# Placing every in-between stage of a two-layer decoder trunk by a table, with fused mask-and-maximum passes and a single expert lookup

## The chip, the cores and the metric

The program runs on the 8 NeuronCores of one Trainium2 chip. Each core computes 64 of the 512 output tokens and needs nothing from the others: it recomputes the earlier tokens that its own ones depend on. The metric is device time of the slowest core, in microseconds (us). Cores 0 to 3 are one die and cores 4 to 7 the other.

## The reference, cut to what matters

```python
def reference(x, ...):                                   # x: (1, 512, 1024) float32
    for i in range(2):
        mix = diff_attention(x, ...) if i == 0 else swa_attention(x, ...)
        x = layer_norm(DN_ALPHA * x + mix, ln1_g[i], ln1_b[i])
        x = layer_norm(DN_ALPHA * x + peer(x, ...), ln2_g[i], ln2_b[i])
    return x

def peer(x, w_query, sub_keys, u_emb, v_emb):            # 16384 experts, 8 heads, 16 of them per head
    q = (xb @ w_query).reshape(Tb, 8, 2, 64)
    sc = einsum('thcd,hcnd->thcn', q, sub_keys)          # 128 scores for each half key
    s1, i1 = top_k(sc[:, :, 0], 16);  s2, i2 = top_k(sc[:, :, 1], 16)
    cand = (s1[..., :, None] + s2[..., None, :]).reshape(Tb, 8, 256)
    cidx = (i1[..., :, None] * 128 + i2[..., None, :]).reshape(Tb, 8, 256)
    top_s, pos = top_k(cand, 16)
    eidx = take_along_axis(cidx, pos)                    # the expert lookup
    g = softmax(top_s)
    hval = gelu(einsum('thkd,td->thk', u_emb[eidx], xb)) # one u row of 1024 for each expert
    return einsum('thk,thkd->td', g * hval, v_emb[eidx]) # and one v row of 1024

def one_block(qi, bi):                                   # inside diff_attention
    s = einsum('bqhpd,bkhpd->bhpqk', qi, k) * d ** -0.5
    s = where(kpos <= qpos, s, -inf)
    p = softmax(s);  a = p[:, :, 0] - lam * p[:, :, 1]
    return einsum('bhqk,bkhe->bqhe', a, v)
```

Of the expert layer each token needs 8 x 16 = 128 rows of u and 128 rows of v, 4 KB each, read from HBM at places that only the routing knows.

## The kernel before

**Tiling.** A core's expert work is cut into 8 blocks of 32 tokens (`BLOCKS`): six in the first layer (192 tokens, numbered 0 to 5) and two in the second (its own 64 tokens, blocks 6 and 7). The 128 partitions hold 32 tokens times 4 quarters of heads, so a block takes 32 steps (`STEPS` = 2 heads per quarter x 16 experts) and the program 256. In each step GpSimd (POOL) gathers one u row and one v row for each of the 128 partitions (L533, 1 MB) into one of `RING` = 6 slots. VectorE (DVE) then multiplies u by the tokens and sums (`dot`, L1331). ScalarE (ACT) applies gelu and the gate and spreads the weight over a diagonal (`weigh`, L1067 and L1071). TensorE (PE) adds the weighted v rows up in PSUM (`sum_experts`, L737).

**The loop through the ring.** The gather of step s+6 goes into the slot of step s and so waits for PE to have finished step s. That is the only bound on how far gathers run ahead, with one exception: the first gather of each half block (16 steps, one head of each quarter) waits for `idx_ready`, the expert numbers that DVE works out.

**The stages between the steps.** Everything else of both layers (attention of the next tokens, norms, query products, routing) is cut into stages that stand between the steps. Each engine runs its list in order: step k, then the stages that `plan(engine, m)` has put behind step k of block m, then step k+1. A stage that waits for another engine therefore holds every later step on its own engine. In the kernel before, `plan` puts the lists together from formulas: `late_units` and `unit_plan` for the attention units of the first layer (numbered s, two for each block), `first_norm_plan` for the norm and the query product, `route_plan` for the routing, `first_tile_plan` and `own_block_plan` for the second layer. Table loads of ScalarE stand where its function changes.

**Routing.** `route(m, stage)` on DVE has 6 parts for each of the two half blocks. Part 0 takes the 16 best of each half's 128 scores, part 1 the 16 best of their 256 sums. Part 2 turns positions into two ranks, parts 3 and 4 look up the expert numbers for the first and the second half key (compare with 0..15, multiply by the number, sum over 16, each over 256 elements), and part 4 ends in `idx_ready`. Part 5 makes the gates, for which `weigh` waits. For the first half block of the program, `route_first` does the same for 8 experts at a time, so that the first gather can start early.

**Masks and maxima.** `maxima(s)` takes the scores of one attention unit from PSUM (two maps of 384 or 512 keys): it adds the padding mask to both (L1361), adds the causal mask on 128 columns (L1364), takes the negative maximum (L1366) and scales it (L1367). ScalarE then forms exp(0.125 x + bias) in `exps`.

**Where the second layer hangs.** Blocks 6 and 7 need their tokens' sums of the first layer, then a norm, keys, values and queries, the window attention, another norm and the query product. Only then comes routing, and only then can the first gather of the block be issued. All of that stands between 32 steps of the block before.

## Time and profile before

Three runs took 1072.66 us in the median (1069.92 to 1081.89). The profiled execution took 1078.8 us; the span of its slowest core, core 1, was 1077.0 us, and the other cores' spans lay between 1061.7 and 1073.1 us (core 0, the neighbour of core 1: 1065.1 us).

| what | value |
|---|---|
| median of the runs | 1072.66 us |
| profiled execution, and the span of its slowest core | 1078.8 us, 1077.0 us |
| PE busy | 552.0 us (51%) |
| DVE busy | 659.2 us (61%) |
| ACT busy | 431.4 us (40%) |
| POOL busy | 295.1 us (27%), 256 gathers |
| moved by DMA | 312.34 MB, of it 268.45 MB by the gathers |
| chain that ended last, largest lines | gathers 32%, `dot` 8%, `sum_experts` 6% |

How to read it: no engine is busy for more than two thirds of the span, and the chain of waits names the transfers as its largest member. The strip of 40 slices says where the DMA engines were busy (each digit is a tenth, 9 is 90% or more), and the line below it the GB/s of each slice. A table of stretches gives the same for any stretch in exact shares.

### The profile page before, as it was taken

How to read it: one execution, taken by the hardware profiler on the slowest of the kernel's cores; microseconds unless marked ns; L12 is line 12 of the kernel's file. 1: busy time of each engine (PE TensorE's matmuls, PEld its weight loads, DVE VectorE, ACT ScalarE, POOL GpSimd, SP SyncE). 2: the span in 40 equal slices, each digit the busy share in tenths (PEclk: the TensorE clock that was granted, in tenths of full speed). 3: DMA queues.
4: the chain of work that ended last, by engine and by line, in shares of the span. 5: the costliest groups of instructions: out<-in, count | busy, mean ns of one | idle time of the engine just before them, and what ended most of it. 6: DMA issues, size and time to landing. Idle time of an engine off the chain costs nothing.

```text
span 1077.0 us, 13675 instructions; the slowest of 8 cores (1061.7 to 1077.0 us)
## 1 busy us (share of the span) xinstructions
PE 552.0 (51%) x4994; PEld 267.0 (25%) x4994; DVE 659.2 (61%) x1597; ACT 431.4 (40%) x1019; POOL 295.1 (27%) x263
## 2 busy tenths in 40 slices
PE   4898963356335555446345113373566356733332
PEld 3786741112112112113112000030333023310000
DVE  3656236666687786886476125864665875678344
ACT  3665324354536536455325112152433343343222
POOL 0000002332323343233223114334423332233440
PEclk9899985567566666567566555565666666665555
DMA  6449602999699999999999999999999899889994
GB/s 186 145 133 291 205 30 78 314 334 330 232 305 338 301 337 332 321 343 303 340 327 341 318 335 337 340 335 331 341 335 310 309 324 344 280 293 324 339 340 200
DMA packets 45475, 312.34 MB, mean 290 GB/s; under 512 B 5464, under 2 KB 6360, under 8 KB 11488
## 3 DMA queue, kind: packets, MB, share of 16 engines
q0 software_dynamic: 36864, 268.45, 74.3%
q1 hardware_dynamic: 8544, 43.02, 12.9%
q8 instruction: 39, 0.64, 0.2%
q14 instruction: 28, 0.23, 0.1%
HBM read 311.19 MB, written 0.26 MB: 289 GB/s over the span
## 4 chain that ended last, share of the span: by engine, by line
DMA 34%; PE 25%; DVE 25%; ACT 11%; issue 4%; POOL 1%; SPq 0%; POOLq 0%; ACTq 0%; DVEq 0%
DMA ring<-in_pk_uv,ew_eidx 32%; DVE ring L1331 8%; PE accA L737 6%; DMA da_w<-in_da_w 3%; ACT ew_by_token L1099 2%; ACT ew_gelu L1067 2%; ACT ew_diag L1071 1%; PE accB L691 1%; PE cb L651 1%; PE cb L858 1%; DVE ew_stats L1411 1%; PE cb L869 1%; ACT L1067 1%; POOL ring L533 1%; ACT L963 1%
## 5 line engine op out<-in xcount | busy, mean ns | idle before, releaser
L533 POOL DMA_INDIRECT ring<-in_pk_uv,ew_eidx x256 | 294.3, 1149 | 757.9 <-PE accA L737 562.0
L737 PE MATMUL accA<-ring,ew_diag 128*32 128x256 f32 x2048 | 247.4, 574 | 463.9 <-ACT ew_diag L1071 460.4
L1331 DVE SCALAR_TENSOR_TENSOR ring<-ring,ew_xrep 128x1024 f32<-128x1024 f32 x256 | 310.0, 1223 | 212.8 <-DMA ring<-in_pk_uv,ew_eidx 211.0
L1067 ACT ACTIVATE ew_gelu<-sel,ew_h 128x32 f32<-128x32 f32 x256 | 81.8, 320 | 424.4 <-DVE ring L1331 420.1
L737 PEld LDWEIGHTS accA<-ring,ew_diag 128*32 128x32 f32 x2048 | 53.9, 134 | 628.0 <-ACT ew_diag L1071 578.4
L1071 ACT ACTIVATE ew_diag<-ew_gelu,ew_gates 128x32 f32<-128x32 f32 x256 | 82.3, 321 | 9.2
L1339 DVE TENSOR_TENSOR da_whl<-da_w,da_whl 128x1024 fp32r<-128x1024 f32 x24 | 29.3, 1221 | 20.5 <-ACT da_whl L937 20.5
L1099 ACT ACTIVATE ew_by_token<-cb 32x256 f32<-32x256 f32 x48 | 18.0, 375 | 44.5 <-PE cb L651 17.9
L937 ACT ACTIVATE da_whl<-da_w 128x1024 fp32r<-128x1024 f32 x24 | 25.3, 1059 | 25.3 <-DMA da_w<-in_da_w 25.0
L1067 ACT ACT_TABLE_LOAD x27 | 34.6, 1283 | 0.5
L691 PE MATMUL accB<-ew_wq,ew_xTb 128*32 128x256 f32 x384 | 32.6, 500 | 0.5 <-ACT ew_xTb L1021 0.5
L570 PE MATMUL accA<-da_xh,da_whl 128*128 128x512 f32 (+1 forms) x64 | 23.7, 370 | 17.4 <-DVE da_xl L1522 13.8
L651 PE MATMUL cb<-da_wo,da_oT 128*32 128x256 f32 x384 | 28.6, 461 | 0.4 <-ACT da_oT L1003 0.4
L1405 DVE SCALAR_TENSOR_TENSOR ew_xB<-ew_xB,ew_by_token 32x1024 f32<-32x1024 f32 x8 | 9.7, 1213 | 23.4 <-ACT ew_by_token L1099 23.4
L571 PE MATMUL accA<-da_xl,da_whl 128*128 128x512 f32 (+1 forms) x64 | 23.1, 361 | 0.0
L572 PE MATMUL accA<-da_xh,da_whl 128*128 128x512 f32 (+1 forms) x64 | 22.9, 358 | 0.0
L1213 DVE MAX8 ew_top<-ew_sc 128x8 f32<-128x128 f32 x32 | 7.8, 284 | 24.5 <-ACT ew_sc L1042 24.5
L570 PE MATMUL accB<-da_xh,da_whl 128*128 128x512 f32 (+1 forms) x64 | 21.4, 335 | 0.3 <-DVE da_whl L1339 0.3
L572 PE MATMUL accB<-da_xh,da_whl 128*128 128x512 f32 (+1 forms) x64 | 21.2, 332 | 0.0
L571 PE MATMUL accB<-da_xl,da_whl 128*128 128x512 f32 (+1 forms) x64 | 21.2, 332 | 0.0
L1331 DVE DVE_READ_ACCUMULATOR ring<-ring,ew_xrep 128x1 f32 x256 | 20.8, 81 | 0.0
L1361 DVE TENSOR_TENSOR cb<-cb,da_pad 128x1024 f32<-128x1024 f32 (+1 forms) x12 | 13.7, 1141 | 11.5 <-PE cb L611 11.5
(232 smaller groups left out, 998.1 us busy)
## 6 DMA issues: line engine op xcount, KB each, us to landing
da_w<-in_da_w SPq DMA_DIRECT2D x24, 512.0 KB, 4.9
ew_sw_w<-in_sw_w SPq DMA_DIRECT2D x1, 5120.0 KB, 24.8
da_wo<-in_da_w_o SPq DMA_DIRECT2D x4, 1024.0 KB, 9.8
ring<-in_pk_uv,ew_eidx POOLq DMA_INDIRECT x256
ew_wo<-in_sw_w_o SPq DMA_DIRECT2D x1, 4096.0 KB, 39.3
ew_wq<-in_pk_wq SPq DMA_DIRECT2D x1, 4096.0 KB, 45.8
ew_wq<-in_pk_wq SPq DMA_DIRECT2D x1, 3072.0 KB, 13.4
da_x_stage<-in_x_t SPq DMA_DIRECT2D x4, 512.0 KB, 9.7
```

What stands on the lines that cost most here:

```text
L533: pool.indirect_dma_start(out=ring[s % RING], out_offset=None, in_=a[f"pk_uv{int(m >= BLOCKS0)}"], in_offset=bass.IndirectOffsetOnAxis(ap= ...
L570: pe.matmul(part, whl[:, slot, 0, cols], xh[:, c, toks], start=(c == 0), stop=False)
L571: pe.matmul(part, whl[:, slot, 0, cols], xl[:, c, toks], start=False, stop=False)
L572: last = pe.matmul(part, whl[:, slot, 1, cols], xh[:, c, toks], start=False, stop=(c == C - 1))
L651: last = pe.matmul(bank[quad], oT0[:, c], wo[:, c, cols], start=(c == 0), stop=(c == HEADS - 1))
L691: last = pe.matmul(accB[quad, 1, 0:D // QUARTERS], xTb[:, c], wq[:, c, cols], start=(c == 0), stop=(c == C - 1))
L737: pe.matmul(accA[quad, m % 2, 0:D // QUARTERS], diag[:, s % 4], ring[s % RING][:, D:][:, cols], start=(k == 0), stop=(k == STEPS - 1)).the ...
L1067: act.activation(spread[:, s % 4], sel[:], ACT.Gelu, scale=h[:, m % 2, at]).then_inc(gelu_done, 1)
L1071: act.activation(diag[:, s % 4], spread[:, s % 4], ACT.Copy, scale=gates[:, m % 2].rearrange("p a b -> p (a b)")[:, at]).then_inc(diag_rea ...
L1099: last = act.activation(by_token[part, cols], bank[quad, 0:D // QUARTERS], ACT.Copy)
L1331: dve.scalar_tensor_tensor(out=u, in0=u, scalar=1.0, in1=xrep[:, b], op0=ALU.mult, op1=ALU.mult, accum_out=h[:, b, k:k + 1]).then_inc(dot_ ...
L1339: dve.tensor_tensor(whl[:, g % SLOTS, 1], w[:, g % W_RING], whl[:, g % SLOTS, 0].bitcast(F32), ALU.subtract).then_inc(wl_ready, 1)
```

## The change

1. `BETWEEN`, a table of three dictionaries (PE, ACT, DVE), takes the place of all the formulas but that for the last norm. Its keys are step numbers of the whole program (0 to 255), its values the stages behind that step. The stages are the same as before and are, on each engine, in much the same order; most stand behind another step than before. The lists of POOL and of the queue of SP, and the steps themselves, stay.
2. `maxima`: the causal mask is added first. Then one instruction for each of the two maps adds the padding mask, multiplies by -0.125, writes back and keeps the minimum. `exps` takes the scores with scale -1.
3. `route`: 5 parts in place of 6. One lookup over 2 x 256 elements serves both half keys, and `route_first` looks up 2 x 128 elements at once.

```diff
+BETWEEN = {
+    "pe": {
+        0: [("turn_exps0", 3), ("values", 3), ("turn_out", 2)], 1: [("turn_out", 3), ("scores", 4)], 6: [("mix", 1)],
...
+        20: [("route", 1)], 22: [("turn_out", 4), ("turn_out", 5)], 32: [("scores", 6)], 33: [("mix", 2)],
...
+    "dve": {
...
+        22: [("head_moment", 2)], 23: [("route", 1, 0), ("route", 1, 1), ("head_norm", 2), ("route", 1, 2)],
+        25: [("route", 1, 3)], 27: [("route", 1, 4)], 28: [("route", 1, 5)], 30: [("route", 1, 6)],
...
+        186: [("route", 6, 1), ("route", 6, 2), ("route", 6, 3)], 189: [("route", 6, 4)],
...
+        218: [("route", 7, 0), ("route", 7, 1), ("route", 7, 2), ("route", 7, 3)], 226: [("route", 7, 4)],
...
-        ROUTE_PARTS = 6
...
+        ROUTE_PARTS = 5
...
-            return {k: [stage for part in parts for stage in part.get(k, [])] for k in range(STEPS)}
+            return {k: BETWEEN[engine].get(m * STEPS + k, ()) for k in range(STEPS)}
...
-                act.wait_ge(nmax0_ready, s + 1)
+                act.wait_ge(nmax0_ready, 2 * (s + 1))
...
-                                          scale=SCALE, accum_out=rsum0[:, s % 2, r:r + 1])
+                                          scale=-1.0, accum_out=rsum0[:, s % 2, r:r + 1])
...
-                elif part < 5:
-
-                    eq, half = cand[:, hh], part - 3
-                    own.link(dve.tensor_tensor(eq, rank[:, half].unsqueeze(2).broadcast_to([P, K, K]),
-                                               iota_rank[:].unsqueeze(1).broadcast_to([P, K, K]), ALU.is_equal))
-                    own.link(dve.tensor_tensor(eq, eq, idf[:, half, hh].unsqueeze(1).broadcast_to([P, K, K]),
+                elif part == 3:
+
+                    own.link(dve.tensor_tensor(equal, rank[:].unsqueeze(3).broadcast_to([P, 2, K, K]),
+                                               iota_rank[:].unsqueeze(1).unsqueeze(1).broadcast_to([P, 2, K, K]),
+                                               ALU.is_equal))
+                    own.link(dve.tensor_tensor(equal, equal, idf[:, :, hh].unsqueeze(2).broadcast_to([P, 2, K, K]),
                                                ALU.mult))
-                    own.link(dve.tensor_reduce(eij[:, half], eq, AX.X, ALU.add))
-                    if half == 0:
-                        return
+                    own.link(dve.tensor_reduce(eij[:], equal, AX.X, ALU.add))
...
-                own.link(dve.tensor_tensor(cb[:, 0:2, 0:L], cb[:, 0:2, 0:L],
-                                           pad[:, 0:L].unsqueeze(1).broadcast_to([P, 2, L]), ALU.add))
...
-                own.link(dve.tensor_reduce(nmax0[:, s % 2], cb[:, 0:2, 0:L], AX.X, ALU.max, negate=True))
-                dve.tensor_scalar(nmax0[:, s % 2], nmax0[:, s % 2], SCALE, None, ALU.mult).then_inc(nmax0_ready, 1)
+                for r in range(2):
+                    dve.tensor_tensor_reduce(out=cb[:, r, 0:L], in0=cb[:, r, 0:L], in1=pad[:, 0:L], scale=-SCALE,
+                                             scalar=-NEG, op0=ALU.add, op1=ALU.min,
+                                             accum_out=nmax0[:, s % 2, r:r + 1]).then_inc(nmax0_ready, 1)
```

The step behind which DVE puts out the expert numbers, for the half blocks after the first, and the last step that PE must have finished before the first gather of that half block finds its slot free:

| gathers from step | free slot after | numbers before | numbers now |
|---|---|---|---|
| 16 | 10 | 4 | 6 |
| 32 | 26 | 30 | 25 |
| 48 | 42 | 36 | 37 |
| 64 | 58 | 52 | 55 |
| 80 | 74 | 58 | 58 |
| 96, 112 | 90, 106 | 76, 82 | 79, 84 |
| 128, 144 | 122, 138 | 104, 110 | 105, 111 |
| 160, 176 | 154, 170 | 136, 142 | 134, 150 |
| 192 | 186 | 188 | 186 |
| 208 | 202 | 195 | 198 |
| 224 | 218 | 220 | 218 |
| 240 | 234 | 227 | 236 |

The gates of the first half of block 7, for which ScalarE waits in step 224, stood behind step 220 and stand behind step 226 now.

DVE at the end of block 0, steps 28 to 31, before (L1331 is a step's dot, L1213 to L1225 the 16 best, L1258 to L1262 a lookup, L1272 the expert numbers of gather 32, L1401 the head norm of block 2):

```order
L1331 SCALAR_TENSOR_TENSOR ring,ew_h<-ring,ew_xrep 128x1024 [waits ew_got5,ew_dve_step]
L1399 RECIPROCAL da_rstd<-da_rms 128x2 [waits ew_rms_ready]
...
L1258 TENSOR_TENSOR ew_scratch<-ew_rank,iota_rank 128x256 [waits ew_dve_step]
L1260 TENSOR_TENSOR ew_scratch<-ew_scratch,ew_idf 128x256 [waits ew_dve_step]
L1262 TENSOR_REDUCE ew_eij<-ew_scratch 128x16 [waits ew_dve_step]
L1331 SCALAR_TENSOR_TENSOR ring,ew_h<-ring,ew_xrep 128x1024 [waits ew_got0,ew_dve_step]
L1258 TENSOR_TENSOR ew_scratch<-ew_rank,iota_rank 128x256
L1260 TENSOR_TENSOR ew_scratch<-ew_scratch,ew_idf 128x256 [waits ew_dve_step]
L1262 TENSOR_REDUCE ew_eij<-ew_scratch 128x16 [waits ew_dve_step]
L1265 SCALAR_TENSOR_TENSOR ew_eidf<-ew_eij 128x16 [waits ew_dve_step]
L1272 CAST ew_eidx<-ew_eidf 128x16 [waits ew_dve_step]
```

The first dot here is that of step 29 and the second that of step 30, so the numbers follow the dot of step 30. The same place now, from the dot of step 23 (L1333 is the dot):

```order
L1333 SCALAR_TENSOR_TENSOR ring,ew_h<-ring,ew_xrep 128x1024 [waits ew_got5]
L1218 MAX ew_top<-ew_sc 128x8 [waits ew_sc_out]
...
L1259 CAST ew_rank<-ew_half_u 128x32 [waits ew_dve_step]
L1333 SCALAR_TENSOR_TENSOR ring,ew_h<-ring,ew_xrep 128x1024 [waits ew_got0,ew_dve_step]
L1333 SCALAR_TENSOR_TENSOR ring,ew_h<-ring,ew_xrep 128x1024 [waits ew_got1]
L1262 TENSOR_TENSOR ew_scratch<-ew_rank,iota_rank 128x512
L1265 TENSOR_TENSOR ew_scratch<-ew_scratch,ew_idf 128x512 [waits ew_dve_step]
L1267 TENSOR_REDUCE ew_eij<-ew_scratch 128x32 [waits ew_dve_step]
L1268 SCALAR_TENSOR_TENSOR ew_eidf<-ew_eij 128x16 [waits ew_dve_step]
L1275 CAST ew_eidx<-ew_eidf 128x16 [waits ew_dve_step]
```

The numbers of gather 32 now follow the dot of step 25, five steps earlier, with one lookup of 512 elements.

DVE ahead of gather 224, the first of block 7, before (from the dot of step 219):

```order
L1331 SCALAR_TENSOR_TENSOR ring,ew_h<-ring,ew_xrep 128x1024 [waits ew_got3,ew_dve_step]
L1247 TENSOR_TENSOR ew_shifted<-ew_tops 128x16
...
L1262 TENSOR_REDUCE ew_eij<-ew_scratch 128x16 [waits ew_dve_step]
L1331 SCALAR_TENSOR_TENSOR ring,ew_h<-ring,ew_xrep 128x1024 [waits ew_got4,ew_dve_step]
...
L1272 CAST ew_eidx<-ew_eidf 128x16 [waits ew_got3,ew_got2,ew_got4,ew_got1,ew_got5,ew_got0,ew_dve_step]
```

and now, from the dot of step 218 (all that stands between it and the expert numbers is routing):

```order
L1333 SCALAR_TENSOR_TENSOR ring,ew_h<-ring,ew_xrep 128x1024 [waits ew_got2]
L1218 MAX ew_top<-ew_sc 128x8 [waits ew_sc_out]
...
L1267 TENSOR_REDUCE ew_eij<-ew_scratch 128x32 [waits ew_dve_step]
L1268 SCALAR_TENSOR_TENSOR ew_eidf<-ew_eij 128x16 [waits ew_dve_step]
L1275 CAST ew_eidx<-ew_eidf 128x16 [waits ew_got3,ew_got2,ew_got4,ew_got1,ew_got5,ew_got0,ew_dve_step]
```

The dots of steps 219 and 220 now come after the numbers, not before them. Block 6 is alike, with the dots of 187 and 188.

## Rows read from the trace of the kernel before

**Rows 1.** The page: DMA busy tenths and GB/s in 40 slices, core 1.

```profile
DMA  6449602999699999999999999999999899889994
GB/s 186 145 133 291 205 30 78 314 334 330 232 305 338 301 337 332 321 343 303 340 327 341 318 335 337 340 335 331 341 335 310 309 324 344 280 293 324 339 340 200
```

**Rows 2.** Stretches, core 1: us, engines' busy us (count), PE clock, DMA share, GB/s.

```profile
181.00:281.00 100.00, 46.95 (x533) 17.60 (x533) 67.77 (x168) 48.77 (x112) 33.00 (x30) 0.62 0.99 323
281.00:295.00 14.00, 5.11 (x34) 1.17 (x34) 9.84 (x33) 3.36 (x12) 4.48 (x4) 0.50 0.37 137
...
850.00:870.00 20.00, 5.41 (x40) 1.04 (x40) 16.88 (x53) 7.22 (x18) 7.11 (x7) 0.50 0.86 281
...
910.00:930.00 20.00, 14.70 (x125) 6.83 (x124) 8.77 (x15) 6.48 (x16) 4.83 (x5) 0.67 0.77 262
...
960.00:965.00 5.00, 1.08 (x8) 0.20 (x8) 4.63 (x19) 1.19 (x5) 2.13 (x2) 0.50 0.42 108
...
1000.00:1050.00 50.00, 17.29 (x128) 3.21 (x128) 19.79 (x32) 10.61 (x33) 22.02 (x17) 0.50 0.99 339
1050.00:1064.00 14.00, 5.88 (x48) 1.21 (x48) 6.20 (x11) 3.53 (x11) 2.34 (x2) 0.50 0.90 377
```

**Rows 3.** Stretches, core 0: us, POOL busy (count), PE clock, DMA share, GB/s.

```profile
270.00:300.00 30.00, 7.83 (x7) 0.54 0.74 266
840.00:980.00 140.00, 46.02 (x44) 0.61 0.93 318
1000.00:1030.00 30.00, 15.20 (x10) 0.50 0.99 340
```

**Rows 4.** The same of core 1.

```profile
270.00:300.00 30.00, 9.12 (x9) 0.58 0.70 238
840.00:980.00 140.00, 44.14 (x43) 0.61 0.91 310
```

**Rows 5.** Timeline of POOL, core 1: start us, us, instruction, idle before it.

```profile
272.99 0.94 POOL L533 DMA_INDIRECT ring<-in_pk_uv,ew_eidx  x1 [0.89 <-PE accA L737]
289.56 1.67 POOL L533 DMA_INDIRECT ring<-in_pk_uv,ew_eidx  x1 [15.63 <-PE accA L737]
...
852.77 0.94 POOL L533 DMA_INDIRECT ring<-in_pk_uv,ew_eidx  x1 [10.37 <-PE accA L737]
...
962.60 0.93 POOL L533 DMA_INDIRECT ring<-in_pk_uv,ew_eidx  x1 [9.78 <-PE accA L737]
```

**Rows 6.** Timeline of DVE, core 1: gathers 32 and 192 ahead.

```profile
289.11 0.17 DVE L1272 CAST ew_eidx<-ew_eidf 128x16 uint32<-128x16 f32 x1
...
839.86 0.49 DVE L1213 MAX8 ew_top<-ew_sc 128x8 f32<-128x128 f32 x2 [3.33 <-ACT ew_sc L1042]
...
842.34 1.23 DVE L1331 SCALAR_TENSOR_TENSOR ring<-ring,ew_xrep 128x1024 f32<-128x1024 f32 x1
...
846.40 1.23 DVE L1331 SCALAR_TENSOR_TENSOR ring<-ring,ew_xrep 128x1024 f32<-128x1024 f32 x1
...
849.50 1.23 DVE L1331 SCALAR_TENSOR_TENSOR ring<-ring,ew_xrep 128x1024 f32<-128x1024 f32 x1
...
852.32 0.17 DVE L1272 CAST ew_eidx<-ew_eidf 128x16 uint32<-128x16 f32 x1
```

**Rows 7.** Groups of DVE by form: us busy, mean ns | idle before.

```profile
L1258 DVE TENSOR_TENSOR ew_scratch<-ew_rank,iota_rank 128x256 f32<-128x256 f32 x30 | 12.7, 424 | 0.2
...
L1361 DVE TENSOR_TENSOR cb<-cb,da_pad 128x1024 f32<-128x1024 f32 x8 | 9.8, 1231 | 9.1 <-PE cb L611 9.0
L1366 DVE TENSOR_REDUCE da_nmax<-cb 128x2 f32<-128x1024 f32 x8 | 9.8, 1224 | 0.3
L1376 DVE SCALAR_TENSOR_TENSOR da_E<-da_E,da_ratio 128x512 f32<-128x512 f32 x8 | 6.0, 752 | 0.3
...
L1311 DVE TENSOR_TENSOR ew_scratch<-ew_rank,iota_rank 128x128 f32<-128x128 f32 x4 | 1.2, 292 | 0.1
```

199 lines of the change are left out of this document (106 added, 93 removed).

## The prediction

> **What bounds the kernel now.** I read the page first. The strip of 40 slices [rows 1] shows the DMA engines at 90% or more from the eighth slice to the last but one, but for a 6 in the eleventh slice and a few 8s near the end; the rate dips there too, to 232, 280 and 293 GB/s. All 256 gathers lie in that part, and no compute engine is busy for two thirds of the span. So transfers are the bound, and a stage costs something only where it keeps DMA from having a gather to work on.
>
> The table of stretches then says where that is so [rows 2]. In the plain stretch 1000 to 1050 us, where only steps run, the share is 0.99 at 339 GB/s. 17 gathers are issued there, so one takes about 50/16.2 = 3.1 us (16.2 is 339 GB/s x 50 us over 1.05 MB). Four stretches fall short of it. Between 281 and 295 us the share is 0.37, which is 0.63 x 14 = **8.8 us** without work. Between 850 and 870 it is 0.86 (2.8 us), between 910 and 930 0.77 (4.6 us), between 960 and 965 0.42 (2.9 us).
>
> POOL's timeline names three of these gaps [rows 5]. After the gather at 272.99 us nothing is issued for 15.63 us, before the one at 852.77 for 10.37 us, before the one at 962.60 for 9.78 us. The profile puts these waits down to PE, since PE's semaphore is among those waited for. The rows of DVE show the real end of the first two: the expert numbers are written at 289.11 us, and the gather starts at 289.56; they are written at 852.32, and it starts at 852.77 [rows 5, 6]. These are gathers 32, 192 and 224, the ones of which the kernel's formulas give the numbers 4, 2 and 2 steps after the slot is free. All other half blocks have them 6 steps early or more. The fourth gap, 910 to 930 us, is another thing: there PE is held up by the window attention's chain and frees no slots.
>
> **The stall at gather 32.** The numbers move from behind step 30 to behind step 25. Five steps of 3.1 us and a shorter lookup (below) put them some 16 us earlier, at about 273 us, when gather 31 was issued at 272.99 [rows 5]. The free slot (step 26) then decides, and the gap of 8.8 us has no cause left. What must hold for it is that the chain ahead (attention output, norm, queries, scores) also gets done 5 steps sooner. DVE is busy for 67.77 of the 100 us before it, ACT for 48.77 and PE for 46.95 [rows 2], so there is room. This work is not new, only packed tighter: PE now has values, turn and scores behind steps 0 and 1 and waits there for ACT and DVE. That hold costs nothing while the ring covers it. Six slots of 3.1 us are 18.5 us, and a step's own way through DVE, ACT and PE uses some 4 of it. If that cover is gone, the price is whatever exceeds about 14 us.
>
> How much of 8.8 us does the program gain? The neighbour counts here. Core 0 and core 1 move 340 and 339 GB/s in the plain stretch, 679 together, and core 1 reaches 377 in the last 14 us, when core 0 comes to its end [rows 2, 3]. So a core that idles leaves rate to the other. Between 270 and 300 us the two moved 266 + 238 = 504 GB/s [rows 3, 4]: 1 - 504/679 = 26% of 30 us, **7.7 us** lost by the pair. I take 7.7, not the core's own 8.8; the bounds are 0 (the chain isn't ready) and 8.8.
>
> The Trainium skill, in DMA: Bandwidth & Descriptors, section Specifications, gives 716 GB/s for the two cores of a stack, 358 each. By that rule the total is what is shared out and the pair's loss counts, which makes the sum 15 us; the trace agrees in kind, at 679 together.
>
> If each core's own idle counted instead (8.8 and the 8.0 of the next part), the sum below would be 17.3 us, not 15.
>
> **The two starts of the second layer.** Gather 192: its numbers now follow the dot of step 186, not that of 188. Before, the 16 best began at 839.86 us and the numbers came at 852.32; in between stood the dots at 842.34, 846.40 and 849.50 [rows 6]. Two of the three go behind them now (2 x 1.2 us), and the lookup is 0.5 us shorter: 2.9 us earlier. Further, the scores' copy on ACT now comes directly behind the queries, ahead of the copies of tokens that stood before it. DVE waited 3.33 us for it [rows 6], so this gives 0 to 3.3 us; I take 1.5, since what PE does ahead of it stays. 4.4 us earlier is more than the 2.8 us idle there. Gather 224 is the same with an idle time of 2.9 us. Together 5.7 us.
>
> The gap of 4.6 us in 910 to 930: stages of the window attention stand 1 to 3 steps later on DVE and ACT (the addition of the projected rows behind step 211, not 209), so that more dots are done before DVE waits. But PE now does both halves of the output product behind one step. Bounds 0 and 4.6; I take the middle, 2.3. In all 8.0 us of the core's 12.6 (0.09 x 140) [rows 4]. The pair lost 1 - 628/679 of 140 us there, 10.5 us [rows 3, 4], so the 8.0 are worth 8.0 x 10.5/12.6 = **6.7 us**.
>
> **Shorter passes.** One lookup was 6 instructions of 424 ns, 2.54 us [rows 7]. It is now 3 over 512 elements. Between 256 (424 ns) and 1024 elements (1231 ns) that is some 690 ns each, 2.08 in all: 0.5 us less, 15 times. Only the three late ones above lie on the path. In `route_first` six of 292 ns become three of 424 before the first gather: **0.5 us** on the path, as POOL has nothing to do until then. `maxima` for 512 keys had 1231 + 1224 ns for mask and maximum [rows 7]; two fused passes should take 752 ns each, as the product with a sum does at that width: 0.95 us less, 12 times. The trace has no instruction of this kind: should it make two passes, it is 2 x 1.4 us, 0.4 more than now. Either way it lies in DVE's idle time (32 of the 100 us from 181 us on) [rows 2] and counts as nothing; the unit ahead of the first norm ends before DVE waits for ACT there.
>
> **What moves later.** The numbers of gather 240 stand behind step 236, with its slot free after 234. DVE is there 1.3 us after gather 236 lands, works for 2.5 us, and three transfers (9.3 us) still lie ahead: no gap. The gates for step 224 stand behind step 226, so ACT and PE halt for two steps, 6 us, plus their own way of 4: 10 of 14 us. Again no gap, but little is left. SP's queue keeps its list, its waits (the last `values`, the last first norm, the last query product) come 5, 0 and 3 steps later; the bytes are the same and later steps hide them.
>
> **Sum.** 0.5 + 7.7 + 6.7 = 14.9, rounded to **15 us**. Against the profiled execution, 1078.8 us, that gives 1063.8. That execution lies 6.1 us above the median of the runs; the median, 1072.66, becomes 1057.7, and I say **1058 us**.
>
> **Rivals.**
> - *The packed chain is not ready* (the change does not do what its table says). DVE stands behind step 23 waiting for scores that PE and ACT can't give sooner. For it: the first block has the attention of the next one to finish too. Against it: the room above. The stall shrinks by half (3.9 us) and the second layer gives half (3.3): 1072.7 - 7.7 = 1065.
> - *The queue gets fuller everywhere.* From 181 to 281 us the rate is 323 GB/s, not 339, at a share of 0.99 [rows 2]. If thinly filled queues are the reason and better placing lifts this to 334 over the 320 us up to 500, that is 3.3% of it, 10.6 us more: 1047. Against it: stages also stand in tighter bunches now, up to six behind one step of DVE.
> - *The gaps only move.* The pair of cores is at its limit so often that a stall saved comes back as lower rate later. The pair's loss of 26% between 270 and 300 us speaks against it. 1072.
> - *Bunches hold PE beyond the ring.* Slower. Behind steps 14, 18, 44, 68, 94, 181, 207 and 213 PE now has three or four stages in a row, some of which wait for ACT stages one step on, which in turn wait for that step's dot. From the point where PE ends a step more than 14 us after its gather landed, each further us is idle DMA. Eight places at 3.5 us are 28 us, against the 7.7 + 0.5 that remain: 1072.7 + 20 = 1093. If only half the places do it, 1079. For it: ring and slack were already short at 910 us. Against it: rows with PE busy under half the time.
>
> **Chances.** Forecast 0.50 (1052 to 1063), chain not ready 0.18 (1063 to 1069), fuller queue 0.14 (1043 to 1052), gaps only move 0.08 (1069 to 1075), bunches 0.10 (1076 to 1093). The range 1046 to 1073 leaves out most of the bunches, half of the fuller queue and a bit of the fourth, under 2 in 10. Some 1% (10.7 us) is what a measurement of this kernel tells from no change. Faster by more: the fuller queue and nearly all of the forecast, 0.61. Slower by more: the worse part of the bunches, 0.07. The rest 0.32.
>
> **What would show it.** In the changed kernel's profile the stretch about 281 us should have a share of 0.95 or more, with POOL idle for no more than about 5 us before gather 32 (right step), or still above 8 us (chain not ready). Gathers 192 and 224 should be issued with under 7 us of idle time. The group of 256-element lookups should be gone, with 15 of 512 elements at about 690 ns, and the fused passes near 0.75 us. The first gather should be issued 0.5 us earlier. In the plain stretch, 339 GB/s should not change. I am wrong if the rate outside the four gaps moves by more than 1%, or if new gaps show at steps 18 to 24, 94 to 105 or 224.

## The result, and the profile after

The changed kernel takes **1060.45 us** in the median of 4 runs (1058.72 to 1066.98), the kernel before 1074.2 us beside it (4 runs, 1069.92 to 1081.89). The ratio is 0.9856, with a 95% interval from 0.9809 to 0.9902. I had said 1058 us, a gain of 15 us; 1.44% of 1074.2 us is 15.5 us, and the medians are 13.75 us apart. The ratios here and below leave out executions in which the cores of one die were granted a lower clock and ran some per cent longer (here that of 1066.98 us). The profiled execution took 1061.54 us, its slowest core (core 1) 1059.7.

The total came out as forecast. The way to it did not, as the trace shows. First the strip of the page, 40 slices of 26.5 us of core 1, with DMA's busy tenths and GB/s, and the chain of waits by line:

```profile
DMA  6459702999999999989997999999999999999994
GB/s 188 133 162 286 224 13 94 322 342 335 316 341 323 321 309 337 330 307 331 310 325 238 327 339 338 336 341 335 333 340 331 328 349 337 328 331 334 342 336 195
...
DMA ring<-in_pk_uv,ew_eidx 41%; DVE ring L1333 5%; PE accA L742 5%; DMA da_w<-in_da_w 3%; POOL ring L538 2%; ACT ew_by_token L1104 1%; PE cb L656 1%; ACT ew_gelu L1072 1%; PE accB L696 1%; ACT ew_diag L1076 1%; DVE ew_stats L1413 1%; PE cb L863 1%; ACT ew_xrep L1063 1%; PE accA L586 1%; ACT L1072 1%
```

The 6 of the eleventh slice and the 8s near the end [rows 1] are gone. In their place stands a new dip, the 7 in the 22nd slice with 238 GB/s, and a small one, the 8 in the 18th. The table of stretches (columns as in [rows 2]) says the same in exact shares:

```profile
281.00:295.00 14.00, 8.83 (x108) 2.92 (x112) 7.22 (x20) 2.67 (x9) 4.14 (x4) 0.62 1.02 343
540.00:561.00 21.00, 8.42 (x90) 3.52 (x90) 19.94 (x69) 6.17 (x16) 3.45 (x3) 0.66 0.75 263
561.00:580.00 19.00, 7.97 (x64) 2.15 (x64) 12.86 (x27) 5.50 (x18) 8.75 (x8) 0.50 0.88 278
850.00:870.00 20.00, 7.99 (x80) 4.13 (x73) 17.87 (x42) 7.36 (x17) 5.68 (x5) 0.57 1.00 351
910.00:930.00 20.00, 12.05 (x152) 5.62 (x144) 12.66 (x20) 10.90 (x24) 8.10 (x7) 0.74 1.00 329
960.00:965.00 5.00, 2.36 (x20) 0.78 (x24) 2.41 (x10) 3.32 (x11) 1.09 (x1) 0.50 0.97 320
...
985.00:1030.00 45.00, 15.24 (x116) 2.94 (x120) 25.43 (x47) 12.22 (x33) 18.49 (x15) 0.50 0.99 342
```

All four gaps of before are full now: 1.02 where 0.37 stood, 1.00 for 0.86, 1.00 for 0.77, 0.97 for 0.42. The program is further on at each of these times than it was before, so the count by gathers (idle DMA from landing to landing, mean of the cores) is the firmer one: 7.9 us at gathers 31 and 32, 1.8 at 191 and 192, 5.1 at 208 to 218 and 3.1 at 223 and 224 have become 0.0, 0.1, 0.6 and 0.2. The plain stretch, now at 985 to 1030 us, moves 342 GB/s (339 before). But 540 to 561 us has a share of 0.75, which is 5 us without work, and the next stretch 0.88.

POOL's timeline (columns as in [rows 5]) has the issues of gathers 32, 110, 112, 192 and 224:

```profile
272.41 1.75 POOL L538 DMA_INDIRECT ring<-in_pk_uv,ew_eidx  x1 [2.67 <-PE accA L742]
...
545.80 0.94 POOL L538 DMA_INDIRECT ring<-in_pk_uv,ew_eidx  x1 [21.88 <-PE accA L742]
...
557.56 1.58 POOL L538 DMA_INDIRECT ring<-in_pk_uv,ew_eidx  x1 [8.41 <-PE accA L742]
...
841.09 1.67 POOL L538 DMA_INDIRECT ring<-in_pk_uv,ew_eidx  x1 [4.33 <-DVE ew_eidx L1275]
...
944.43 1.66 POOL L538 DMA_INDIRECT ring<-in_pk_uv,ew_eidx  x1 [5.59 <-DVE ew_eidx L1275]
```

Gather 32 waits 2.67 us, not 15.63; 192 and 224 wait 4.33 and 5.59, not 10.37 and 9.78. They still wait for the numbers, but earlier gathers under way cover it. The waits of 21.88 us before gather 110 and 8.41 before 112 are new.

**Where the new gap comes from.** The table puts ACT's exponentials of block 4 behind step 103 and the DVE stage that feeds them behind step 105. ACT's row, PE's next step behind it, and from DVE the last work before the dot of step 105, that dot, and the subtraction that ACT waits for:

```profile
543.50 0.21 ACT L1052 ACTIVATE ew_shifted<-ew_shifted 128x16 f32<-128x16 f32 x1 [22.67 <-DVE ew_shifted L1252]
```

```profile
544.34 1.08 PE L742 MATMUL accA<-ring,ew_diag 128*32 128x256 f32 x8 [22.09 <-ACT ew_diag L1076]
```

```profile
527.13 0.28 DVE L1230 FIND_INDEX8 ew_idx<-ew_top,ew_scratch 128x8 uint32<-128x128 f32 x1
538.50 1.23 DVE L1333 SCALAR_TENSOR_TENSOR ring<-ring,ew_xrep 128x1024 f32<-128x1024 f32 x1 [11.10 <-DMA ring<-in_pk_uv,ew_eidx]
...
543.29 0.17 DVE L1252 TENSOR_TENSOR ew_shifted<-ew_tops 128x16 f32<-128x16 f32 x1
```

Gather 105 shares its time with the 5 MB load of `sw_w`, so its packets, told apart by their order, run from about 519 to about 537 us. DVE waits 11.10 us for it, with two stages listed behind that ACT needs. ACT stands for 22.67 us and holds gelu 104; PE is late by as much, and POOL gets no free slot for 21.88 us. The load itself has moved too: SP issues it once PE has finished its last `values` stage, which stood behind step 96 and stands behind step 101 in the table. In the trace of before it stretches gather 101 or 102, on every core; now it stretches 105 or 106, the steps with the bunched stages. As long as the load runs, DMA is not short of work. Once it ends, only the gathers already issued are left, while DVE (busy 19.94 of 21 us), ACT and PE catch up with block 4's routing and the mix of 4.8 us: the queue runs empty at gather 112.

The gap is not on all cores. The six kernels with this order behind steps 103 to 105 (this one and, below, e2, e4, e5, e8 and e9) give 48 cores. On 25 of them ACT's wait was 20 us or more (22.7 in the mean); these fall back by 8.3 us between gathers 110 and 116 (3.7 to 10.7), measured against the trace of before. On the 17 with a wait of 16.6 us or less nothing is lost (from 2.5 us lost to 2.3 won), and the six in between lose 3.6 in the mean. On 23 of the 25 it is gather 105 that the load stretches, on all of the 17 it is 106. In the trace of this kernel the cores with the gap are 1, 2, 5 and 6, its four slowest.

**The passes**, in DVE's groups by form:

```profile
L1367 DVE CUSTOM_DVE_ANT_0 cb<-cb,da_pad 128x512 f32<-128x512 f32 x16 | 10.8, 713 | 0.3
L1265 DVE TENSOR_TENSOR ew_scratch<-ew_scratch,ew_idf 128x512 f32<-128x512 f32 x15 | 10.4, 692 | 0.5
L1262 DVE TENSOR_TENSOR ew_scratch<-ew_rank,iota_rank 128x512 f32<-128x512 f32 x15 | 10.3, 690 | 0.2
L1267 DVE TENSOR_REDUCE ew_eij<-ew_scratch 128x32 f32<-128x512 f32 x15 | 10.3, 686 | 0.5
...
L1367 DVE CUSTOM_DVE_ANT_0 cb<-cb,da_pad 128x384 f32<-128x384 f32 x8 | 4.3, 582 | 0.1
L1367 DVE DVE_READ_ACCUMULATOR2_ANT da_nmax<- 128x1 f32 x24 | 3.3, 139 | 0.0
```

**Where the lead is made.** A time for each gather's landing can be had from the packets of its queue. How much sooner gather n lands than in the trace of before, in the mean over the 8 cores, is the lead. Its growth over a piece of the program is what that piece gave:

```
piece, by gathers       what lies there                    growth, us
first gather            all before it                       +3.6
  0 to  31              plain and tight first block         +0.6
 31 to  56              the stall at 32                    +11.1
 56 to 110              middle of the table                 -1.4
110 to 116              the new gap                         -3.9
116 to 186              stages of block 5, window attention +2.2
186 to 256              starts of the second layer, end    +10.1
```

That is 22.2 us, more than the runs' 14 to 15: this one execution of before lay 4 to 6 us above its median, and the leads at the last gather differ by 14 us from core to core (on the way by up to 22). The table is a mean over the cores, and the runs' time is that of the slowest core. So I use the table for where, and the runs for how much.

### The profile page after: what moved, and what is told of

Same layout as the page of the kernel before. It is cut to its first block, busy times and chain, and to the rows that moved or that the text cites. A ratio compares the mean times of both kernels' runs of the same rounds, so it can differ in the third digit from the quotient of the medians.

```text
span 1059.7 us, 13610 instructions; the slowest of 8 cores (1034.8 to 1059.7 us)
## 1 busy us (share of the span) xinstructions
PE 554.0 (52%) x4994; PEld 268.7 (25%) x4994; DVE 640.0 (60%) x1558; ACT 431.1 (41%) x1019; POOL 302.2 (29%) x263
## 4 chain that ended last, share of the span: by engine, by line
DMA 44%; PE 21%; DVE 18%; ACT 8%; issue 5%; POOL 2%; SPq 0%; DVEq 0%; POOLq 0%; ACTq 0%
DMA ring<-in_pk_uv,ew_eidx 41%; DVE ring L1333 5%; PE accA L742 5%; DMA da_w<-in_da_w 3%; POOL ring L538 2%; ACT ew_by_token L1104 1%; PE cb L656 1%; ACT ew_gelu L1072 1%; PE accB L696 1%; ACT ew_diag L1076 1%; DVE ew_stats L1413 1%; PE cb L863 1%; ACT ew_xrep L1063 1%; PE accA L586 1%; ACT L1072 1%
## 5 line engine op out<-in xcount | busy, mean ns | idle before, releaser
L538 POOL DMA_INDIRECT ring<-in_pk_uv,ew_eidx x256 | 301.4, 1177 | 733.5 <-PE accA L742 515.3
L1333 DVE SCALAR_TENSOR_TENSOR ring<-ring,ew_xrep 128x1024 f32<-128x1024 f32 x256 | 310.5, 1225 | 269.7 <-DMA ring<-in_pk_uv,ew_eidx 268.3
L742 PE MATMUL accA<-ring,ew_diag 128*32 128x256 f32 x2048 | 243.1, 581 | 376.3 <-ACT ew_diag L1076 375.0
L742 PEld LDWEIGHTS accA<-ring,ew_diag 128*32 128x32 f32 x2048 | 56.2, 136 | 540.8 <-ACT ew_diag L1076 476.3
L575 PE MATMUL accA<-da_xh,da_whl 128*128 128x512 f32 (+1 forms) x64 | 23.0, 360 | 17.8 <-DVE da_xl L1524 14.5
L1104 ACT ACTIVATE ew_by_token<-cb 32x256 f32<-32x256 f32 x48 | 18.0, 375 | 30.2 <-PE cb L656 15.5
L577 PE MATMUL accA<-da_xh,da_whl 128*128 128x512 f32 (+1 forms) x64 | 22.2, 347 | 0.0
L641 PE MATMUL cb<-da_v,da_ET 128*32 128x128 f32 x352 | 18.9, 380 | 4.2 <-ACT da_ET L980 4.2
L1333 DVE DVE_READ_ACCUMULATOR ring<-ring,ew_xrep 128x1 f32 x256 | 21.0, 82 | 0.0
L616 PE MATMUL cb<-da_rot_k,da_rot_q 64*32 64x512 f32 (+1 forms) x192 | 17.8, 808 | 4.9 <-issue 4.9
L968 ACT ACTIVATE da_E<-cb,da_nmax 128x512 f32<-128x512 f32 (+1 forms) x24 | 15.4, 648 | 9.4 <-DVE da_nmax L1367 9.2
```

What stands on the lines that cost most here:

```text
L538: pool.indirect_dma_start(out=ring[s % RING], out_offset=None, in_=a[f"pk_uv{int(m >= BLOCKS0)}"], in_offset=bass.IndirectOffsetOnAxis(ap= ...
L575: pe.matmul(part, whl[:, slot, 0, cols], xh[:, c, toks], start=(c == 0), stop=False)
L577: last = pe.matmul(part, whl[:, slot, 1, cols], xh[:, c, toks], start=False, stop=(c == C - 1))
L742: pe.matmul(accA[quad, m % 2, 0:D // QUARTERS], diag[:, s % 4], ring[s % RING][:, D:][:, cols], start=(k == 0), stop=(k == STEPS - 1)).the ...
L1104: last = act.activation(by_token[part, cols], bank[quad, 0:D // QUARTERS], ACT.Copy)
L1333: dve.scalar_tensor_tensor(out=u, in0=u, scalar=1.0, in1=xrep[:, b], op0=ALU.mult, op1=ALU.mult, accum_out=h[:, b, k:k + 1]).then_inc(dot_ ...
```

## The experiments

All 12 runs, each with its ratio to the kernel before, run beside it on the same chip (its medians were 1083.55 to 1084.25 us there). Growth of the lead is against the same trace of before; since that is from another chip, runs are compared with each other, not with zero. e1 to e4 ran on one chip, e5 to e8 on a second, e9 to e12 on a third. The growths come from one execution each. Those of e3 and e4 took 1080.77 and 1087.91 us, 12 and 9 us more than their medians; on cores 0 to 3 alone the differences below come out within 0.5 us of those of all cores (7.3 for the start, 8.0 for the late part).

| run | table: start, middle, late | passes | ratio (95%) | 31 to 56 | 56 to 110 | 110 to 116 | 186 to 256 | DMA idle, us |
|---|---|---|---|---|---|---|---|---|
| kernel before | old, old, old | old | 1 | 0 | 0 | 0 | 0 | 33.2 |
| e11_maxima_only | old, old, old | maxima | 0.9966 (0.9942 to 0.9990) | 1.4 | 0.0 | -0.3 | -1.7 | 32.9 |
| e1_passes_only | old, old, old | new | 0.9959 (0.9933 to 0.9984) | 2.1 | 0.6 | -0.1 | -1.3 | 28.8 |
| e3_start_only | new, old, old | new | 0.9857 (0.9838 to 0.9877) | 8.7 | 0.4 | -0.1 | -1.8 | 24.6 |
| e4_late_old | new, new, old | new | 0.9948 (0.9928 to 0.9968) | 9.6 | -3.8 | -5.7 | -1.8 | 28.8 |
| e2_table_only | new, new, new | old | 0.9927 (0.9905 to 0.9949) | 9.7 | -4.5 | -6.1 | 5.4 | 24.2 |
| e5_changed_again | new, new, new | new | 0.9904 (0.9868 to 0.9941) | 9.8 | -3.2 | -3.5 | 6.9 | 21.0 |
| e6_stages_104 | new, 2 rows mended, new | new | 0.9856 (0.9821 to 0.9890) | 9.7 | -3.4 | -0.9 | 5.6 | 17.8 |
| e7_middle_old | new, old, new | new | 0.9827 (0.9788 to 0.9866) | 8.7 | -0.2 | -0.6 | 4.9 | 17.2 |
| e12_middle_old_again | new, old, new | new | 0.9829 (0.9795 to 0.9862) | 8.9 | 0.3 | -0.0 | 5.9 | 17.4 |
| e10_middle_old_old_passes | new, old, new | old | 0.9873 (0.9835 to 0.9911) | 7.3 | -2.3 | 0.0 | 3.6 | 20.1 |
| e9_numbers_30 | new, but numbers 32 late | new | 0.9943 (0.9916 to 0.9970) | 4.5 | -2.7 | -3.4 | 6.4 | 25.5 |
| e8_numbers_28 | new, numbers 32 behind 28 | new | one run | 10.1 | -2.7 | -3.9 | 6.0 | 21.4 |

DMA idle is the time, weighted by the share of the 16 engines without a packet, from the first gather's start to the last one's landing, mean of the cores (22.6 in the changed kernel's first trace).

### What the passes do, and what the table does

`e1_passes_only`: the new code with the formulas' places.

```diff
-        25: [("route", 1, 3)], 27: [("route", 1, 4)],
+        27: [("route", 1, 0)], ..., 30: [("route", 1, 3)], 31: [("route", 1, 4)],
...
-        186: [("route", 6, 1), ("route", 6, 2), ("route", 6, 3)],
+        186: [("route", 6, 1)], ..., 188: [("route", 6, 3), ("route", 6, 4)],
```

> The fused passes and the lookup over both halves, with every stage where the formulas of before put it. My theory (the table brings the gain, the passes nearly nothing): 0.5 us before the first gather and 0.5 us less at each of the two late numbers (gathers 192 and 224), 1 to 2 us in all, so 1072 to 1073 us against 1074, ratio 0.9985; POOL idle before gather 32 still about 15 us, the stretch 281 to 295 us still at a DMA share of about 0.4, no new gap at gather 112. Rival (the passes also bring the 3.6 us by which the first gather came earlier in the changed kernel): first gather at about 175 us on core 1 and some 4 to 5 us faster, ratio 0.996.

Measured 0.9959, 4.4 us. The size is the rival's, but not its mechanism. The first gather lands 1.5 us before that of the trace of before in the mean of the cores, not 3.6. The stall stands as it was, by the stretch 281 to 295 us of core 1 (us, POOL busy, PE clock, DMA share, GB/s) and by POOL's timeline:

```profile
281.00:295.00 14.00, 6.35 (x6) 0.50 0.41 133
```

```profile
285.71 1.67 POOL L757 DMA_INDIRECT ring<-in_pk_uv,ew_eidx  x1 [16.45 <-DVE ew_eidx L1494]
```

`e2_table_only`: the old code with the table's places.

```diff
+        def plan(engine, m):
+            return {k: BETWEEN[engine].get(m * STEPS + k, ()) for k in range(STEPS)}
```

> The table, with the old passes (mask, maximum and scaling apart, one lookup for each half). My theory: all but 1 to 2 us of the change, so about 1061 to 1062 us, ratio 0.987 to 0.989; gather 32 issued with under 5 us of POOL idle, the gap at gather 112 still there (it comes from the order, DVE's (4,2) stage and first head norm behind step 105). Rival (the shorter passes are needed for the tighter chain of block 1): POOL idle before gather 32 comes back by 2 us or more and the ratio is above 0.991. Rival on the first gather (its place is decided by passes): it is issued at 178 us, not 175.

Measured 0.9927, less of the gain than I expected (0.987 to 0.989). It is 2.5 us less than the changed kernel has in its second measurement (0.9904, on another chip, some 4.6 us to either side) and 7.7 us less than in its first (0.9856). Up to gather 56 its lead grows like the others' (9.7), so the shorter passes are not what lets block 1's chain be ready. From gather 56 to 116 it loses 10.6 us. e5 loses 6.7 there, but e4, with the new passes and on e2's chip, 9.5; so it is not shown that the old passes make the middle dearer.

### The stall at gather 32

`e3_start_only`: the new passes, and only the stages up to step 31 and block 1's routing at the table's places.

```diff
 e1_passes_only -> e3_start_only, one row of many
-        30: [("route", 1, 3)], 31: [("route", 1, 4)],
+        23: [("route", 1, 0), ("route", 1, 1), ("head_norm", 2), ("route", 1, 2)], 25: [("route", 1, 3)], 27: [("route", 1, 4)],
```

> The new passes, and only the stages up to step 31 and block 1's routing where the table puts them; all later ones as the formulas have them. It prices the stall at gather 32. Pair theory (what the two cores of a pair lost together counts, as in my sum): 7.7 us more than with the passes alone, ratio 0.991. Rival (the gap costs more than its idle time, as the emptied queue takes some 15 gathers to fill again; landings in the two traces came apart by 7 us at gather 32 and by 4 more up to gather 56): 11 us, ratio 0.988. Rival (gaps only move): ratio 0.998. The gaps before gathers 192 and 224 and at 910 us stay, and there is no gap at gather 112.

Measured 0.9857, the ratio of the whole change from this part alone. Against the passes alone that is 0.0102, 11 us, with some 3.5 us to either side. By the landings it is 8.7 - 2.1 = 6.6 us. The seven kernels with the early start and the new passes (e3 to e8 and e12) grow by 8.7 to 10.1 us there, 9.4 in the mean; those without the early start, e1 and e11, by 2.1 and 1.4, 1.75 in the mean. The difference of 7.6 us is nearly my price of 7.7, and at the lower end of what the runs allow. Both ratios that I had written down, 0.991 for the pair and 0.988 for the rival (11 us, with a price of refilling the queue), lie above what was measured, since the passes gave more than I had counted. As a difference to e1 the runs' middle value is the rival's 11, and the landings' is mine. The runs alone don't decide between them, and a price of refilling the queue is neither shown nor ruled out here.

`e8_numbers_28` and `e9_numbers_30`: the changed kernel with the numbers of gather 32 moved back.

```diff
-        25: [("route", 1, 3)], 27: [("route", 1, 4)], 28: [("route", 1, 5)], 30: [("route", 1, 6)],
+        28: [("route", 1, 3), ("route", 1, 4), ("route", 1, 5)], 30: [("route", 1, 6)],                  # e8
+        30: [("route", 1, 3), ("route", 1, 4), ("route", 1, 5), ("route", 1, 6)],                        # e9
```

> The changed kernel with block 1's numbers behind step 28 in place of 25. Before, with the numbers behind step 30 and the slot free after 26, DMA idled 8.8 us. By steps of 3.1 us, two steps sooner leave 8.8 - 6.2 = 2.6 us of idle DMA before gather 32 on core 1 (and one step sooner than that none). Rival (a threshold, as the five gathers under way still cover it): none. Rival (the idle time belongs to the chain and not to the step): 5 us or more.

> The changed kernel with nothing but block 1's numbers (and its stages that stood behind 27 and 28) put behind step 30, where the formulas had the numbers. Behind 28 they cost nothing. It prices the stall alone, in a chain that is otherwise early. Pair theory: 7.7 us of the changed kernel's gain go, ratio 0.997 against 0.9904, POOL waits some 15 us before gather 32 for the numbers' DVE stage. Rival (what start_only showed against the passes alone, 11 us): ratio 1.000. Rival (the gap only moves): ratio unchanged within 0.003.

The issue of gather 32 in e8, and then in e9, in POOL's timeline of core 1 (the chains start at times that differ by some us, so the waits are to be compared, not the times):

```profile
283.73 0.94 POOL L692 DMA_INDIRECT ring<-in_pk_uv,ew_eidx  x1 [6.89 <-DVE ew_eidx L1429]
```

```profile
282.68 0.93 POOL L691 DMA_INDIRECT ring<-in_pk_uv,ew_eidx  x1 [13.33 <-DVE ew_eidx L1428]
```

and the stretches, e8's 281 to 295 and e9's 270 to 285 us:

```profile
281.00:295.00 14.00, 4.68 (x5) 0.50 0.95 285
```

```profile
270.00:285.00 15.00, 1.86 (x2) 0.53 0.61 196
```

Behind step 28, POOL waits 6.89 us and DMA has work (0.95): a threshold, as the rival said, and not the 2.6 us of idle time that I expected. By this one execution the numbers may stand two steps behind the one that frees the slot (26) at no cost: its growth up to gather 56 is 10.1, the largest of all experiments. Behind step 30 the gap is back, but smaller than the 7.7 us expected: 0.0039 or 4.2 us by the ratios (interval some 5 us to either side, so that they alone exclude neither none nor 7.7), 9.8 - 4.5 = 5.3 us by the landings. So by the landings some 5 of the 7.6 us belong to the place of the last stage and some 2 to the rest of the chain. A likely reason, not tried by itself, is that before, DVE had both top-16 stages, a head norm and one half of the lookup between the dots of steps 27 and 30, and ran late itself. My sum put the whole price on the last stage's step.

### The second layer's starts

`e4_late_old`: the changed kernel with all that the formulas have behind step 158 or later put back there.

```diff
-        186: [("route", 6, 1), ("route", 6, 2), ("route", 6, 3)],
+        186: [("route", 6, 1)], ..., 188: [("route", 6, 3), ("route", 6, 4)],
```

> The changed kernel with all stages that the formulas put behind step 158 or later (the window attention and the routing of both second-layer blocks) back at the formulas' places. It prices the second layer's starts. My sum had them at 6.7 us; landings in the two traces come apart there by 8.9 us (2.1 at gather 192, 3.3 from 208 to 216, 3.5 at gather 224). So 6.7 to 9 us slower than the changed kernel: 1067 to 1069.5 us, ratio 0.992 to 0.994, with POOL idle some 10 us before gathers 192 and 224. Rival (these gaps are made up later, since the cores of a pair take the rate that one leaves): within 3 us of the changed kernel, ratio below 0.989.

Measured 0.9948, against 0.9904 of the changed kernel on another chip (4.8 us, with some 4.5 to either side) and 0.9856 in its first measurement (10 us). POOL's waits before gathers 192 and 224 are back in its timeline, core 1:

```profile
855.38 0.94 POOL L718 DMA_INDIRECT ring<-in_pk_uv,ew_eidx  x1 [9.80 <-DVE ew_eidx L1455]
...
965.23 0.94 POOL L718 DMA_INDIRECT ring<-in_pk_uv,ew_eidx  x1 [9.21 <-DVE ew_eidx L1455]
```

By the landings from gather 186 on, the kernels with the old late part have -1.3 to -1.8, those with the new one and the new passes 4.9 to 6.9: 7.6 us by the means, where I had 6.7. The runs give less. e3 and the kernel of e7 and e12 (below) differ in nothing but the late part, and their ratios, 0.9857 and 0.9828 in the mean, are 3.1 us apart (some 3.5 to either side, on different chips). Start and late part together are 0.9959 - 0.9828 = 0.0131, 14.2 us by the runs and 7.6 + 7.6 = 15.2 by the landings: the sum is firm, its division between the two is not.

### The middle of the table

`e6_stages_104`:

```diff
-        104: [("route", 4, 0)],
-        105: [("head_norm", 5), ("route", 4, 1), ("route", 4, 2), ("route", 4, 3), ("route", 4, 4), ("route", 4, 5)],
+        104: [("route", 4, 0), ("head_norm", 5), ("route", 4, 1), ("route", 4, 2), ("route", 4, 3)],
+        105: [("route", 4, 4), ("route", 4, 5)],
```

`e7_middle_old`: everything from step 32 to 157 but block 1's routing where the formulas had it.

```diff
-        104: [("route", 4, 0)],
-        105: [("head_norm", 5), ("route", 4, 1), ("route", 4, 2), ("route", 4, 3), ("route", 4, 4), ("route", 4, 5)],
+        102: [("route", 4, 2)], 104: [("route", 4, 3)], 105: [("route", 4, 4)], 106: [("route", 4, 5)],
```

> The changed kernel once more, so that the next two have it beside them. Ratio 0.982 to 0.989; landings lose some 5 us against the kernel before between gathers 110 and 114, as in its first trace.

> The changed kernel with only DVE's first head norm of unit pair 5 and its three stages up to block 4's expert numbers moved from behind step 105 to behind step 104. My theory of the new gap: ACT's exponentials, listed behind step 103, wait for a DVE stage behind step 105, whose dot waits for a gather that shares its time with the 5 MB load; so gelu 104 starts 20 us late and the ring runs dry at gather 112. With the stages one step up they run in the 11 us in which DVE waits for gather 105: ACT's wait before the exponentials under 8 us instead of 22.7, no idle DMA before gather 112, the landings' loss of 5 us between 110 and 114 gone, and 5 us less than the changed kernel, ratio lower by 0.004 to 0.005. Rival (the loss comes from what PE does there, the mix of 4.8 us and the norms behind it, not from the order of those DVE stages): the gap stays at 4 us or more and the ratio is that of the changed kernel.

> The table up to block 1's routing and from step 158 on; everything between stands where the formulas put it. Theory (the middle of the table only costs, 9 us by the difference between the start alone, 0.9857, and the kernel with the late stages put back, 0.9948): 7 to 10 us less than the changed kernel, ratio 0.976 to 0.979, and no gap at gather 112. Rival (only the gap at 112 costs, the rest of the middle is neutral): 5 us less, ratio about 0.981, like the run with the stages moved to step 104. Rival (parts do not add up): no faster than the changed kernel.

The changed kernel itself measured 0.9904 here, a little above what I had expected. ACT's wait ahead of the exponentials, as its timeline has it in e5 (the changed kernel, core 0), e6 and e12 (core 1). Core 0 of e5 and core 1 of e6 are cores whose gather 105 the load stretches, with 15.2 and 17.4 us; in e12 it stretches gather 101:

```profile
546.41 0.22 ACT L1052 ACTIVATE ew_shifted<-ew_shifted 128x16 f32<-128x16 f32 x1 [22.83 <-DVE ew_shifted L1252]
```

```profile
542.01 0.22 ACT L1208 ACTIVATE ew_shifted<-ew_shifted 128x16 f32<-128x16 f32 x1 [10.06 <-DVE ew_shifted L1408]
```

```profile
527.13 0.21 ACT L1236 ACTIVATE ew_shifted<-ew_shifted 128x16 f32<-128x16 f32 x1
```

And the stretch 530 to 570 us of the same three cores:

```profile
530.00:570.00 40.00, 6.05 (x6) 0.61 0.76 260
```

```profile
530.00:570.00 40.00, 6.43 (x7) 0.54 0.99 335
```

```profile
530.00:570.00 40.00, 14.13 (x13) 0.67 0.99 327
```

22.83 us of wait and a share of 0.76 become 10.06 and 0.99 with two rows mended, and no wait and 0.99 with the old middle. The wait lies between 4.4 and 10.3 us on the cores of e6, not below 8 on all as expected, but the ring covers 10. The loss from gather 110 to 116 goes from 3.5 to 0.9 us in the mean of the cores; on the worst core of each it goes from 8.5 to 2.6. The ratios, 0.9904 and 0.9856, are the 5 us apart that I expected; their intervals overlap, so it is the trace that shows the mechanism, and the runs agree in size. The load stands where it stood in e5 and still stretches gather 105 or 106, so it does no harm by itself; whether moving only the load back would also close the gap was not tried. PE's mix stands behind step 105 in e6 as well, so it is not what made the gap.

The old middle gives 0.9827: 8.3 us less than the changed kernel (0.0077, with 0.005 to either side), as forecast, though both ratios are higher than I had said (0.976 to 0.979 for e7). It puts back the load as well as the stages: gathers 100 and 101 are the stretched ones there. What it has beyond e6 lies between gathers 56 and 110, where e2, e4, e5, e6, e8 and e9, all with the table's middle, lose 2.7 to 4.5 us (the first trace of the changed kernel 1.4), and those with the old middle and the new passes lose at most 0.2. Idle DMA accounts for about 1 of these 3 us (3.7 us from gather 56 to 110 in e6, 2.9 in e7, mean of the cores). Which of the stages there costs them was not tried.

### The passes once more, and the kernel that is ahead of both

`e10_middle_old_old_passes` is the table of e7 with the old passes. `e11_maxima_only` is the kernel before with this edit alone:

```diff
-                own.link(dve.tensor_tensor(cb[:, 0:2, 0:L], cb[:, 0:2, 0:L],
-                                           pad[:, 0:L].unsqueeze(1).broadcast_to([P, 2, L]), ALU.add))
...
-                own.link(dve.tensor_reduce(nmax0[:, s % 2], cb[:, 0:2, 0:L], AX.X, ALU.max, negate=True))
-                dve.tensor_scalar(nmax0[:, s % 2], nmax0[:, s % 2], SCALE, None, ALU.mult).then_inc(nmax0_ready, 1)
+                for r in range(2):
+                    dve.tensor_tensor_reduce(out=cb[:, r, 0:L], in0=cb[:, r, 0:L], in1=pad[:, 0:L], scale=-SCALE,
+                                             scalar=-NEG, op0=ALU.add, op1=ALU.min,
+                                             accum_out=nmax0[:, s % 2, r:r + 1]).then_inc(nmax0_ready, 1)
```

> The kernel with the middle put back, with the old passes in place of the fused ones and the single lookup. It prices the passes where no gap is left. The passes alone gave 4.4 us on the kernel before (1.7 to 7.2) and I had counted 1.5. Theory A (they gave it by shorter late numbers and shorter gaps; trace: idle DMA 33.2 to 28.8 us in the mean of the cores): with the gaps gone they are worth 0 to 1.5 us, ratio within 0.0015 of the run of the same table beside it. Theory B (shorter lists on DVE bring every step a little): 3 to 5 us, ratio higher by 0.003 to 0.005.

> The kernel before with only the fused maxima (0.95 us less on DVE for each of 12 units), the lookup and the order as before. Theory A (the lookup at the late numbers gave the passes' gain): ratio 0.999 to 1.000. Theory B (the maxima gave it, since PE's and ACT's waits for a unit get shorter): ratio 0.996 to 0.997. The intervals are about 0.003 to either side, so only a clear outcome counts.

> The kernel with the middle put back once more, beside the others: ratio 0.979 to 0.986, and some 7 us less than the changed kernel's 0.9904.

The maxima alone give 0.9966, 3.7 us (1.1 to 6.3), of the 4.4 that the passes give together; the medians are only 2.1 us apart. With no gap left, the passes are still worth 0.9873 - 0.9829 = 0.0044, 4.8 us (some 5.5 to either side). Three pairs of kernels (e1 and before, e2 and e5 on two chips, e10 and e12) price them at 4.4, 2.5 and 4.8 us; weighted by their intervals that is 4 us with 2 to either side. This is theory B's size, and since e11 leaves the late numbers as they were, it speaks against A; the intervals of e10 and e11 reach A's 1.5 and 1.1 us, so A is not excluded by either alone. The landings put a part of it where the 12 units stand: e10 falls behind e12 by 1.2 us up to gather 31, by 1.6 more up to 56 and by 2.6 more up to 110, and has 0.5 to 0.6 us of idle DMA at each of the gathers 49, 50 and 92, where e12 has 0.2 or less. But e10 also loses 3.6 us from gather 116 on, where no unit stands, and in e11 idle DMA stays at 32.9 us (33.2 before). `maxima` stands between PE's scores and ACT's exponentials, and PE, ACT and DVE wait for each other there behind a step; 0.95 us less would shorten that hold each time. This mechanism is argued from the order and not shown; the gain of some 4 us is what the runs show.

e12 repeats e7: 1066.12 us, 0.9829. Both times this kernel, the table with the old middle, is ahead of the changed kernel (0.9904, 1073.12 us on one of these chips) and 1.7% ahead of the one before.

## Why the prediction was right, and where it wasn't

- **The bound, the four gaps and their causes:** right. All four are gone, and the order removed them: e2 hasn't got them, and e1 still has, though its idle time at gathers 223 and 224 fell from 3.1 to 1.4 us.
- **The stall at 32, 7.7 us:** 7.6 by the landings, 11 (7.5 to 14.5) by the runs, which is right at the lower end. That its price is the pair's loss and not the core's own is not shown: the mean idle time of the cores there is 7.9 us before, so both rules give the same. The reading "numbers 5 steps too late" was too simple, since two of those steps cost nothing, and DVE's own lateness is a likely part of it.
- **The second layer, 6.7 us:** right mechanism, size open: 7.6 us by the landings, 3.1 and 4.8 by the runs (e3 against e7 and e12, e4 against e5). The gap of 910 to 930 us closed completely (4.6 us) where I took the middle, 2.3.
- **0.5 us before the first gather:** in the first trace it came 3.6 us earlier. DVE's timeline splits this: the first unit's maxima begin at 84.62 us before and at 82.34 after, which is 2.3 us ahead of any changed instruction, and so this execution's own; the second unit's at 108.60 and 105.56, 0.8 us more, after the first fused passes; and 0.5 us come from the lookup. In the nine others with all the new passes the first gather's lead lies between -1.8 and 2.3 us, 0.9 in the mean, in the two with none of them at 0.7 and -1.1. So 0.5 is right for the lookup, and some 0.8 of the maxima before the first gather was missed.
- **The passes, counted as nothing:** the term that was mis-sized. The durations were right (713 ns for 752 forecast, 690 for 690), the claim that they lie in DVE's idle time was wrong. They gave 4 us (2 to 6), of which the sum has 0.5 ahead of the first gather. I had looked at DVE's share of busy time, 68%, not at who waits for the maximum.
- **What moves later, counted as nothing:** this is the step that failed, by the prediction's own sign, a new gap at steps 94 to 105. The rule for holds (what exceeds about 14 us is idle) was sound: on the cores with the gap ACT stood for 22.7 us in the mean, 8.7 beyond 14, and they lost 8.3; on the six cores with 17.8 us in the mean they were 3.8 and 3.6. What was wrong is where I applied it. I named the steps 94 to 105 as a place to look and gave PE's stages as the danger, at 0.10 as a rival, and put none of it into the sum. The hold was not by PE's own stages but by ACT's list waiting for DVE's two steps on, at the gather that the 5 MB load slows down. That load, put down as the same bytes that later steps hide, is the one whose wait comes 5 steps later; its bytes were hidden, but the move took it from gather 101 or 102 to 105 or 106, the ones that the lists depended on. By the landings, with the new passes: 3.9 us for the gap (e4, e5, e8, e9 against e1, e3, e7, e12), 3.4 for the tight middle ahead of it, 7.3 together. For the second of these the rival of the bunches names steps 68 and 94, but whether they are what costs it was not tried; its cause is open.
- **Gates behind step 226, gather 240:** right, no gap.

Put together by the landings, so for the mean core and not the slowest: 0.5 for the lookup ahead of the first gather, 7.6 and 7.6 by the landings, 3.5 for the rest of the passes, less 7.3, is 11.9 us. The changed kernel measured 15.5 us (10.5 to 20.5) the first time and 10.4 us (6.4 to 14.3) the second. My 15 was near by luck in part: I missed two terms, and these, 4 us of gain and 7 of loss, partly cancel; which of the two measurements is nearer the true gain stays open, since each lies just outside the other's interval, while the two intervals overlap.

The rule of the Trainium skill (DMA: Bandwidth & Descriptors, Specifications: the rate is shared by the two cores of a stack) agreed in kind again: with the gaps gone, core 0 and core 1 still move 341 and 342 GB/s in a plain stretch (985 to 1030 us), 683 together, against 679 before.
